# Sliding-window attention: the relative bias as a multiplied table of exponentials, the sink in a masked key's row

**Profile.** How to read it: one execution, slowest core, us unless ns; L and a number is a source line. 1 busy time by engine, 2 the same in 40 slices (tenths; PEclk the granted TensorE clock), 3 DMA queues, 4 the chain that set the end, 5 groups by cost and what they waited for, 6 DMA issues and landing times.

```text
span 1345.2 us, 19490 instructions; the slowest of 8 cores (1343.6 to 1345.2 us)
## 1 busy us (share of the span) xinstructions
PE 1239.0 (92%) x6794; PEld 577.0 (43%) x6794; DVE 627.4 (47%) x853; ACT 652.7 (49%) x925; POOL 201.9 (15%) x173
## 2 busy tenths in 40 slices
PE   0579699899989999999899999999999999999997
PEld 0233344445444553333344444444444444444445
DVE  4246755565656333444422223663444443444457
ACT  2257788888989715777622222873013103202343
POOL 3100264410026102010243321000000000000000
PEclk9989799999999999999999999999999999999999
DMA  9992845222083306030166336494223206000026
GB/s 186 199 141 37 142 134 110 64 32 33 13 113 95 49 1 55 1 28 1 64 55 56 28 43 113 134 139 74 32 35 60 32 1 88 7 1 1 1 63 188
DMA packets 97501, 89.07 MB, mean 66 GB/s; under 512 B 37200, under 2 KB 83072, under 8 KB 97280
## 3 DMA queue, kind: packets, MB, share of 16 engines
q0 software_dynamic: 72640, 51.03, 29.9%
q1 hardware_dynamic: 24768, 36.81, 9.2%
HBM read 127.02 MB, written 8.41 MB: 101 GB/s over the span
## 4 chain that ended last, share of the span: by engine, by line
PE 84%; DVE 7%; DMA 3%; issue 3%; ACT 3%; another core or an unknown queue 0%; POOL 0%; DVEq 0%; ACTq 0%; POOLq 0%
PE psb L489 84%; DVE arena L1385 4%; DMA arena<-xo 3%; ACT arena L924 3%; DVE arena L1180 2%; DVE arena L1188 1%; DVE arena L1191 0%; DVE arena L1184 0%; POOL arena L1558 0%; DVEq L63 0%; ACTq L63 0%; DVEq L1765 0%; DVE arena L1317 0%; POOL arena L1562 0%
## 5 line engine op out<-in xcount | busy, mean ns | idle before, releaser
L489 PE MATMUL psb<-arena 128*128 128x512 bf16 (+6 forms) x6794 | 1239.0, 346 | 98.8 <-ACT arena L924 36.9
L489 PEld LDWEIGHTS psb<-arena 128*128 128x128 bf16 (+2 forms) x6794 | 577.0, 99 | 760.6 <-issue 214.6
L924 ACT ACTIVATE arena<-psb 128x1024 bf16<-128x1024 f32 (+5 forms) x595 | 434.2, 786 | 421.1 <-PE psb L489 416.3
L1180 DVE TENSOR_TENSOR arena<-psb,arena 128x512 f32<-128x512 f32 (+2 forms) x222 | 146.5, 661 | 250.5 <-PE psb L489 158.0
L924 ACT ACTIVATE arena<-arena 128x512 f32<-128x512 f32 (+6 forms) x217 | 144.3, 683 | 112.1 <-DVE arena L1188 70.7
L1180 DVE TENSOR_TENSOR arena<-arena 128x512 bf16<-128x512 f32 (+4 forms) x151 | 110.0, 729 | 166.7 <-ACT arena L924 146.1
L1188 DVE SCALAR_TENSOR_TENSOR arena<-psb,arena 128x512 f32<-128x512 f32 (+1 forms) x168 | 121.9, 725 | 133.9 <-PE psb L489 133.9
L924 ACT ACTIVATE arena<-psb,arena 128x512 f32<-128x512 f32 (+2 forms) x109 | 76.9, 708 | 143.8 <-PE psb L489 141.9
L1191 DVE CAST arena<-psb 64x512 bf16<-64x512 f32 (+1 forms) x134 | 92.3, 689 | 87.2 <-PE psb L489 85.7
L1385 DVE RECIPROCAL arena<-psb 64x512 f32<-64x512 f32 x20 | 67.1, 3355 | 27.6 <-PE psb L489 26.9
L1663 POOL TENSOR_TENSOR arena<-arena 128x512 bf16<-128x512 f32 x32 | 40.5, 1267 | 183.5 <-DVE arena L1180 183.5
(11 more groups left out here) (23 smaller groups left out, 55.7 us busy)
## 6 DMA issues: line engine op xcount, KB each, us to landing
arena<-w_ff POOLq DMA_DIRECT2D x16, 1024.0 KB, 14.6
arena<-ada_w POOLq DMA_DIRECT2D x12, 1024.0 KB, 13.2
arena<-xo SPq DMA_DIRECT2D x16, 512.0 KB, 4.3
arena<-xo SPq DMA_DIRECT2D x4, 2048.0 KB, 11.2
out<-arena SPq DMA_DIRECT2D x12, 512.0 KB, 3.7
arena<-xo POOLq DMA_DIRECT2D x4, 1024.0 KB, 34.9
arena<-xs POOLq DMA_DIRECT2D x4, 1024.0 KB, 37.5
arena<-xs SPq DMA_DIRECT2D x8, 512.0 KB, 4.2
```

Source lines behind the costliest of these rows:

```text
L489: return eng.matmul(out, lhsT=lhsT, rhs=rhs, start=start, stop=stop)
L924: return eng.activation(out=out, in_=in_, func=func, **kw)
L1180: return eng.tensor_tensor(out=out, in0=in0, in1=in1, op=op)
```

**Starting point.**

| | before |
|---|---|
| time, median of 3 runs | 1346.96 us (1346.68 to 1347.82) |
| profiled execution: its time / span of its slowest core | 1346.73 us / 1345.2 us |
| busy: TensorE / VectorE / ScalarE / GpSimd | 92% / 47% / 49% / 15% of the span |
| mean granted TensorE clock, slowest core | 0.984 |
| share of TensorE in the chain that ended last | 84% |
| 560 to 580 us (sliding stage): TensorE / VectorE / ScalarE busy | 19.84 / 8.03 / 15.40 us of 20 |
| 640 to 660 us (end of that stage): TensorE busy, granted clock | 15.21 us of 20, 0.91 |

**Reference program.**

```python
kb, vb = band(k), band(v)      # previous block of 128 keys + current block
s = jnp.einsum('bnqhgd,bnkhd->bnhgqk', qb, kb) * (SWA_HEAD ** -0.5)
bucket = rel_bucket(pq[..., :, None] - pk[..., None, :])
s = s + rel_bias[:, bucket]                       # T5 bias, depends on head and distance
band_ok = (dist >= 0) & (dist < WINDOW)           # WINDOW == BLOCK == 128
s = jnp.where(band_ok & k_ok, s, -jnp.inf)
# learned sink logit joins the softmax denominator, one per head
p = softmax(concatenate([s, sink], axis=-1), axis=-1)[..., :-1]
out = einsum('bnhgqk,bnkhd->bnqhgd', p, vb)
```

**Change tried.** The bias is no longer added to the scores. At the start of the dense stage eight matmuls bring the reversed bias table into PSUM and ScalarE writes its exponential back over it, once. In each round ScalarE takes the exponential of two banks at a time (1024 columns), and VectorE multiplies it by the table, in place, in bf16. The sink is written into the table's row of the always masked key; that key and its value are set to zero and its row of the ones set to 1, so the sums hold the sink. The add of the sink on VectorE goes, and ScalarE takes the logarithm from PSUM; the sums of a round on TensorE then wait for the logarithm of the round before. On VectorE the multiplies stand last in a round.

```diff
-DENSE = ([x for g in range(4) for x in (("ks", g), ("vs", g))]
+DENSE = ([("e", q) for q in range(4)] + [x for g in range(4) for x in (("ks", g), ("vs", g))]
...
+        def bias_table(q):                                   # TensorE
+            sel, h0 = q // 2, 8 * (q % 2)
+            pe.wait_ge(d_bf, 2)
+            pe.wait_ge(d_bias, "bias")
+            pe.wait_ge(d_sink, 0)
+            for k in range(2):
+                bank(2 * (q % 2) + k, (a_dense, ("e", q)))
+                ins = mm(PS(2 * (q % 2) + k)[:, :], antiI, ebias[:, sel, h0 + 4 * k:h0 + 4 * k + 4, :])
+            ins.then_inc(*p_dense.up("e", q))
...
-                    bank(2 * sel + gg, (a_slide, ("p", r, 2 * sel + gg)))
-                    mm(PS(2 * sel + gg)[:, :], kt[rp, qcols], qsT[half][rp, 0:4, qcols], True, False)
-            pe.wait_ge(d_bias, "bias")
-            for sel in range(2):
-                for gg in range(2):
-                    h0 = 8 * gg + 4 * half
-                    pb = 2 * sel + gg
-                    mm(PS(pb)[:, :], antiI, bias8[:, sel, h0:h0 + 4, :], False, True).then_inc(*p_slide.up("s", r, pb))
+                    bank(2 * sel + gg, (a_slide, ("p", r, sel)))
+                    ins = mm(PS(2 * sel + gg)[:, :], kt[rp, qcols], qsT[half][rp, 0:4, qcols])
+                ins.then_inc(*p_slide.up("s", r, sel))
...
-                    bank(6, (v_slide, ("sum", r)))
+                    bank(6, (a_slide, ("ln", r)))
...
-                            pe.wait_ge(a_slide, "p", r, 2 * sel + gg)
+                            pe.wait_ge(v_slide, "p", r, sel)
...
         def slide_inverse(r):                                # ScalarE
-            act.wait_ge(v_slide, "sum", r)
-            f(rs[r % 4], rs[r % 4], AF.Ln).then_inc(*a_slide.up("ln", r))
+            act.wait_ge(p_slide, "v", r)
+            if r >= 4:
+                act.wait_ge(v_slide, "y", r - 4)
+            f(rs[r % 4], PS(6)[:, :], AF.Ln).then_inc(*a_slide.up("ln", r))
             act.wait_ge(a_slide, "ln", r)
             f(rs[r % 4], rs[r % 4], AF.Exp, scale=-1.0).then_inc(*a_slide.up("inv", r))
...
-                for pb in range(4):
-                    act.wait_ge(p_slide, "s", r, pb)
+                for sel in range(2):
+                    act.wait_ge(p_slide, "s", r, sel)
                     if r >= 2:
                         act.wait_ge(p_slide, "v", r - 2)
-                    f(Ps[4 * (r % 2) + pb], PS(pb)[:, :], AF.Exp, scale=0.125).then_inc(*a_slide.up("p", r, pb))
+                    f(Ps[2 * (r % 2) + sel], psum_all[:, 1024 * sel:1024 * sel + 1024].rearrange(
+                        "p (a b) -> p a b", a=2), AF.Exp, scale=0.125).then_inc(*a_slide.up("p", r, sel))
             if r >= 2:
                 slide_inverse(r - 2)
...
+        def slide_biased(r):                                 # VectorE
             half = r // 16
-            dve.wait_ge(p_slide, "v", r)
-            dve.wait_ge(a_x, "esink")
-            if r >= 4:
-                dve.wait_ge(v_slide, "y", r - 4)
-            tt(rs[r % 4].rearrange("p (a b) -> p a b", a=4), PS(6)[:, :].rearrange("p (a b) -> p a b", a=4),
-               esink[:, 4 * half:4 * half + 4].unsqueeze(2).broadcast_to([128, 4, 128]), ALU.add).then_inc(
-                *v_slide.up("sum", r))
+            for sel in range(2):
+                dve.wait_ge(a_slide, "p", r, sel)
+                dve.wait_ge(a_dense, "e", 3)
+                p = Ps[2 * (r % 2) + sel].rearrange("p a (c d) -> p a c d", d=128)
+                e = ebias[:, sel, :, :].rearrange("p (a c) d -> p a c d", a=2)[:, :, 4 * half:4 * half + 4, :]
+                tt(p, p, e, ALU.mult).then_inc(*v_slide.up("p", r, sel))
...
-            if 1 <= r <= 32:
-                slide_sum(r - 1)
+            if r < 32:
+                slide_biased(r)
```

More of the change, by code:

```diff
@@ L257, in build_program @@
     eoh_d = din("eoh", [32, 128])
-    sinks_d = din("sinks", [1, 16])
+    sinks_d = din("sinks", [1, 2048])
     small_d = din("small", [128, 24])
@@ L315, in build_program @@
     hv = cons(F32, 4)
-    esink = cons(F32, 8)
     epst = cons(F32, 1)
@@ L384, in build_program @@
     slot_off = [65536 + 8192 * i for i in range(3)] + [155648, 163840, 188416, 196608]
-    bias8 = V(145408, BF16, 2 * 16 * 128, [2, 16, 128])
+    ebias = V(145408, BF16, 2 * 16 * 128, [2, 16, 128])
     xh = [V(126976 + i * 4096, F32, 1024) for i in range(2)]
@@ L398, in build_program @@
     yswa = V(172032, BF16, 8 * T, [8, T])
-    Ps = [V(32768 + i * 1024, BF16, 512) for i in range(8)]
+    Ps = [V(32768 + i * 2048, BF16, 2 * 512, [2, 512]) for i in range(4)]
     rs = [V(40960 + i * 2048, F32, 512) for i in range(4)]
@@ L715, in tensor_program @@
         for what, *at_ in DENSE:
-            if what in ("ks", "vs"):
+            if what == "e":
+                bias_table(at_[0])
+            elif what in ("ks", "vs"):
                 g = at_[0]
@@ L798, in slide_values @@
                     for gg in range(2):
-                        p = Ps[4 * (r % 2) + 2 * sel + gg]
+                        p = Ps[2 * (r % 2) + sel][:, gg, :]
                         rp = slice(64 * gg, 64 * gg + 64)
@@ L1002, in scalar_program @@
         act.wait_ge(g_cons, "wtab")
-        f(wtab[0:16, 127:255], PS(6)[0:16, 0:128], AF.Copy, scale=8.0).then_inc(*a_x.up("wtab"))
+        f(wtab[0:16, 127:255], PS(6)[0:16, 0:128], AF.Copy).then_inc(*a_x.up("wtab"))
         latent_squares(0)
-        act.wait_ge(d_sink, 1)
-        f(esink, esink, AF.Exp).then_inc(*a_x.up("esink"))
         for i in range(2, 10):
@@ L1061, in scalar_program @@
         for what, *at_ in DENSE:
-            if what == "vs":
+            if what == "e":
+                q = at_[0]
+                act.wait_ge(p_dense, "e", q)
+                b = 1024 * (q % 2)
+                f(ebias[:, q // 2, 8 * (q % 2):8 * (q % 2) + 8, :],
+                  psum_all[:, b:b + 1024].rearrange("p (a b) -> p a b", b=128), AF.Exp).then_inc(*a_dense.up("e", q))
+            elif what == "vs":
                 g = at_[0]
@@ L1437, in vector_program @@
                         *v_dense.up(nm, 2))
-                    stt(P4[:, :, 1, :], O4[:, :, 0, :], s0, P4[:, :, 1, :], ALU.mult, ALU.add).then_inc(*v_dense.up(nm))
+                    stt(P4[:, :, 1, :], O4[:, :, 0, :], s0, P4[:, :, 1, :], ALU.mult, ALU.add).then_inc(
+                        *v_dense.up(nm, 3))
+                    dve.wait_ge(v_dense, nm, 3)
+                    if nm == "kprev":
+                        zero = kprev.rearrange("p (n b) -> p n b", b=128)[:, :, 0:1]
+                    else:
+                        zero = vprev[0:1, :, :]
+                    eng.memset(zero, 0.0).then_inc(*v_dense.up(nm))
                 dve.wait_ge(g_cons, "ones")
-                ts(hones, ones_bf[:, 0:64], s0, ALU.mult).then_inc(*v_dense.up("hones"))
-        def slide_sum(r):
+                ts(hones, ones_bf[:, 0:64], s0, ALU.mult).then_inc(*v_dense.up("hones", 0))
+                dve.wait_ge(v_dense, "hones", 0)
+                eng.memset(hones[0:1, :], 1.0).then_inc(*v_dense.up("hones"))
+        def slide_biased(r):
             half = r // 16
-            dve.wait_ge(p_slide, "v", r)
-            dve.wait_ge(a_x, "esink")
-            if r >= 4:
-                dve.wait_ge(v_slide, "y", r - 4)
-            tt(rs[r % 4].rearrange("p (a b) -> p a b", a=4), PS(6)[:, :].rearrange("p (a b) -> p a b", a=4),
-               esink[:, 4 * half:4 * half + 4].unsqueeze(2).broadcast_to([128, 4, 128]), ALU.add).then_inc(
-                *v_slide.up("sum", r))
+            for sel in range(2):
[4 more added lines that the diff above has]
+                tt(p, p, e, ALU.mult).then_inc(*v_slide.up("p", r, sel))
         def slide_scaled(r):
@@ L1572, in gpsimd_program @@
         eng.dma_start(out=antiI, in_=antiI_d).then_inc(*d_bf.landed(2))
-        eng.memset(wtab[0:16, :], NEG * 8.0).then_inc(*g_cons.up("wtab"))
+        eng.memset(wtab[0:16, :], NEG).then_inc(*g_cons.up("wtab"))
         pool.wait_ge(v_x, "wx", 7)
@@ L1638, in gpsimd_program @@
         eng.memset(Vb[1][:, :, 64:128], 1.0).then_inc(*g_cons.up("v_ones", 1))
+        late = False
         for ev in LATENT:
@@ L1652, in gpsimd_program @@
                         src = bass.AP(scr_d.tensor, base - 127 + 4 * hq * 384, [[1, 128], [384, 4], [1, 128]])
-                        eng.dma_start(out=bias8[:, sel, 4 * hq:4 * hq + 4, :], in_=src).then_inc(*d_bias.landed("bias"))
+                        eng.dma_start(out=ebias[:, sel, 4 * hq:4 * hq + 4, :], in_=src).then_inc(*d_bias.landed("bias"))
+                late = True
+            if late and ev[0] == "halo" and ev[1] == 2:
+                pool.wait_ge(d_bias, "bias")
+                eng.dma_start(out=ebias[127:128, 0, :, :].rearrange("p a b -> p (a b)"), in_=sinks_d).then_inc(
+                    *d_sink.landed(0))
         for used in (P_QS0, P_KV, P_QS1):
@@ L1688, in sync_program @@
         copy(eoh[0:32, :], eoh_d).then_inc(*d_eoh.landed(0))
```

(5 more changed lines are left out.)

**Predicted.** It took a loop through the other engines, nearly as long as TensorE's work, to bind the sliding rounds. Rounds -5.8, stage's end -1.0 and table +3.0 gave -3.8 us: 1343 us, 8 times in 10 between 1334 and 1348.

**After the run.** New time over old: 0.9963, so close to no change.

| | before | after |
|---|---|---|
| time, median of 5 runs each | 1346.96 us (1346.43 to 1348.38) | 1342.30 us (1341.04 to 1343.34) |
| ratio after / before | | 0.9963, 95% interval 0.9948 to 0.9977 |
| profiled execution: span of its slowest core | 1345.2 us | 1340.7 us |
| mean granted TensorE clock, that core | 0.984 | 0.984 |

The kernel became 0.37% faster, 4.7 us.

The account below looks back on a forecast made before the run.

Parts of the forecast that it names:

- Most of the 27 us of matmuls would not arrive, because a loop through the other engines binds: Sliding stage: removing the bias matmuls frees 27 us of TensorE over 32 rounds, but two rounds can't go below about 8.6 us.
- A round after of 4.04 us: Sliding stage: exponentials starting about 0.5 us earlier and 0.1 us shorter make two rounds about 8.1 us, a round 4.04 us.
- A round before of 4.22 us, so 5.8 us gained: Sliding stage: from 4.22 us between one round's scores and the next, 0.18 us less a round, 5.8 us over the stage.
- The multiplies cost nothing but in the last round: VectorE in sliding rounds: multiplies of about 0.65 us each stand behind the copy and end before the values need them.
- the feared 1.1 us: VectorE in sliding rounds: each multiply takes 1.1 us at one element a cycle and delays the values.
- About 1 us at the stage's end: End of the sliding stage: the add of the sink leaves the last chain, saving about 1 us.
- The table costs 3.0 us: Making the table: eight matmuls of 1.7 us plus about 1.3 us of waiting, with exponentials of 0.96 us between.
- The sum, -3.8 us, 1343 us: Whole kernel: -5.8 for the rounds, -1.0 for the stage's end, +3.0 for the table; 1343 us.
- The rival on the slow side: Whole kernel: slow multiplies delay the values and, with the table's cost, it ends at 1351 us; any slower outcome 0.11.
- the one on the fast side: Sliding stage: the loop gives way, a round takes 3.6 us and the kernel 1330 us; no chance of its own stated.

**Why the prediction was right, with two of its terms far off.**

The main cause of the measured outcome is a ring through all three engines that sets the sliding rounds: TensorE's scores, ScalarE's exponentials with the logarithm and inverse queued behind them, VectorE's scaling, its copy of the fill queued behind the scaling, TensorE's next fill, values and sums, and then the scores of the round after next. It let only 0.34 us of the 0.85 us of bias matmuls come off a round (4.34 to 4.00 us), 9.9 us over 29 rounds; and 10.5 us were lost ahead of the stage, most of it where the table is made. With the copy put ahead of the scaling in VectorE's queue, and nothing else changed, a round took 3.64 us and the kernel 1330.49 us. That the forecast of the time came out within 1 us is luck: two of its terms were far off and cancelled.

- *Most of the 27 us of matmuls would not arrive, because a loop through the other engines binds.* Right. The fills waited for the copy in the kernel after (16.3 us between 530 and 640 us), and in the kernel before with only its bias matmuls left out, a round went to 4.05 us, not to the 3.37 us of TensorE's own work.
- *A round after of 4.04 us.* Measured 4.00 us. Two rounds went from 8.66 to 7.98 us: the exponentials began 0.54 us earlier behind the scores (1.03 to 0.49), forecast at 0.5, and ScalarE's run from them to the end of the inverse was 0.14 us shorter (3.29 to 3.15), forecast at 0.1. The forecast added these up wrongly by 0.1: 8.6 less 0.5 and 0.1 is 8.0 us, 4.0 us a round, and it wrote 8.1 and 4.04.
- *A round before of 4.22 us, so 5.8 us gained.* This step missed. 4.22 us was one round of a pair; the next one took 4.44 us, since the ring closes over two rounds, and the mean over 29 rounds is 4.34 us. The forecast itself reckoned that two rounds could not be shorter than about 8.6 us, which is 4.3 us each, and then took 4.22 us as the base. The rounds gave 9.9 us, and the first two, with fewer steps, 1.3 us more.
- *The multiplies cost nothing but in the last round.* Right: with them left out the rounds stayed at 4.00 us and the stage became 1.3 us shorter. They took 0.64 us each, forecast at 0.65, so the feared 1.1 us did not occur. The Trainium skill, page "VectorE: DVE Perf Modes", section "The perf-mode tier table (the rule you actually need)", gives bf16 tensor_tensor in SBUF twice the plain rate; by that rule, the trace agrees: 0.64 us for 1024 columns of bf16 and 1.22 us for 2048, where an operation on two tensors of 512 columns of f32 took 0.69 us.
- *About 1 us at the stage's end.* Too small: 1.9 us up to the merge, and 1.9 us more behind it. Before, TensorE idled 3.48 us ahead of the merge and then ran its first matmuls 0.43 us apart for 3.0 us, at half clock, which is 1.5 us lost (an estimate: half of the 3.0 us); after, it idled 1.44 us and the clock stayed at 1.00.
- *The table costs 3.0 us.* This is the step that failed worst: up to the first scores the new kernel lost 10.5 us, 0.8 us of it in a wait behind the memset that zeroes the value row of the masked key, which the forecast did not count. The term held the table's own matmuls (1.7 us) and 1.3 us of waiting for its exponentials, of which only 0.41 us came; it did not ask what the table's banks held. The second matmul waited 4.0 us for VectorE to finish the latent attention's last accumulator, which the first step of the dense stage had not needed before, since it wrote to another bank; and TensorE then ran at half clock for 5.7 us. With the four steps of the table spread among the later keys and values, the wait and the slow stretch were gone, 7.5 us less passed between the last accumulator and the first scores, and the kernel took 1334.89 us.
- *The sum, -3.8 us, 1343 us.* The measured time, 1342.30 us, came out of two errors that nearly cancelled: the gain in and behind the sliding stage was some 15 us and not 6.8, the cost ahead of it 10.5 us and not 3.0.
- The rival on the slow side (multiplies at one element a cycle, 1351 us) is refuted by the 0.64 us; the one on the fast side, a loop that gives way, 1330 us, by the 4.00 us a round, although one swap in VectorE's queue was enough to bring both a round of 3.64 us and 1330.49 us.

Not tried: the swap and the later table together.

**What to carry to other kernels.**

Where engines run in lockstep, follow the ring of waits around and count over how many rounds it closes, and take the mean of as many rounds as the base; work taken from the busiest engine only counts down to the ring's length. An instruction that releases another engine should not stand in its queue behind one that waits for a third. When a step is put at the start of a stage, ask what its PSUM banks held at the end of the last one, and price the clock that an idle TensorE loses with the wait.

**What the runs showed of the hardware that was not expected.**

A wait of 4.03 us on TensorE, at the entry of the dense stage of the kernel after, cost more than itself: the loads behind it came 0.43 us apart for 5.7 us (granted clock 0.83 in the 20 us around them). A wait of 3.48 us ahead of the merge of the kernel before did the same (0.91). The wait of 1.44 us at that place in the kernel after did not (1.00), nor did the waits of 0.95 us in every second round of the sliding stage (1.00 from 530 to 630 us, with TensorE busy for 84.92 us of 100).

A memset of 2048 bf16 elements in one partition took VectorE 1.76 us, while one of 128 partitions by 16 elements took 0.07 us: both write 2048 elements, so the length went by elements per partition and not by all of them. The Trainium skill, page "VectorE: DVE Perf Modes", section "Zero memsets can be issued as uint32 (trn2)", says that a memset takes one cycle per element whatever the type, and that zeros can be written as words of 4 bytes instead, half as many here. The trace agrees in that the time grows with the elements of a partition (1.76 us for 2048, 0.11 us for 64, 0.07 us for 16); only bf16 was written, so no run here shows what another type or the wider words would take.
